# A two-block network on one core: the recurrence's steps get an order per engine

### Which function is being tuned?

```python
def hgrn2_chunk_scan(q, k, v, logf, s0):
    b = jnp.cumsum(logf, axis=3)                      # within each chunk
    b_ref = b[:, :, :, CHUNK // 2:CHUNK // 2 + 1]
    b_last = b[:, :, :, -1:]
    qe = q * jnp.exp(b - b_ref)
    ke = k * jnp.exp(b_ref - b)
    scores = jnp.einsum('bhnik,bhnjk->bhnij', qe, ke)
    scores = jnp.where(mask, scores, 0.0)
    o_intra = jnp.einsum('bhnij,bhnjv->bhniv', scores, v)
    kv = jnp.einsum('bhnjk,bhnjv->bhnkv', k * jnp.exp(b_last - b), v)
    decay = jnp.exp(b_last[:, :, :, 0])
    def step(s, inp):                                 # state from chunk to chunk
        dcy, u = inp
        return dcy[..., None] * s + u, s
    s_final, s_start = lax.scan(step, s0, (decay, kv))
    o_inter = jnp.einsum('bhnik,bhnkv->bhniv', q * jnp.exp(b), s_start)
    return o_intra + o_inter, s_final
    ...

def hgrn2_mixer(h_ctx, h_lat, w_in, lb, g_gain, w_out, need_ctx):
    q, zf_fwd, zf_bwd, v, g = jnp.split(h @ w_in, 5, axis=-1)
    q = silu(q)
    f = lb[d] + (1.0 - lb[d]) * sigmoid(zf)           # per direction d
    logf, k = log(f), 1.0 - f
    ...                                               # both directions, summed
    o = rmsnorm_2(o, g_gain)
    return (o * silu(g)) @ w_out
```

### What does the change do?

The recurrence's order comes from `timed` in place of `scheduled`. Each stream has a fixed number of microseconds by which it is preferred (380 for the turning) or held back (-300 for the odd heads' gates). TensorE, VectorE and ScalarE then run through lists of their own (`by3`), and a semaphore's expected count is taken from the list of the engine that raises it. GpSimd follows the simulated end times. Weights are planned, and banks numbered, in the order in which the steps begin in the simulation. The turning step is cut in two: `chan` (transposes, gain and shift, rounding to the high part) and `clow` (the low part by VectorE), which comes one step later.

```diff
         def channel_steps():
-            for k in range(KT):
-                yield ("chan", "c", k)
+            def turned(g):
+                for k in range(KT):
+                    yield ("chan", g, k)
+                    if k:
+                        yield ("clow", g, k - 1)
+                yield ("clow", g, KT - 1)
+
+            yield from turned("c")
             yield ("done", "context")
             for g in range(NB):
-                for k in range(KT):
-                    yield ("chan", g, k)
+                yield from turned(g)
                 yield ("done", ("hidden", g))
...
             if kind == "chan":
-                return [("chan", step[2] % 2)], [("PE", 0.4), ("DVE", 1.4), ("ACT", 0.6)]
+                return [("chan", step[2] % 2)], [("PE", 0.4), ("DVE", 0.7), ("ACT", 0.6)]
+            if kind == "clow":
+                return [("chan", step[2] % 2)], [("DVE", 0.7)]
...
             if kind == "ws":
-                return [("w", *hg_weights(step))], [("ACT", 1.1), ("DVE", 1.2)]
+                return [("w", *hg_weights(step)), "split"], [("ACT", 1.1), ("DVE", 1.2)]
...
-                "score": lambda: (reads("qe", "k"), [("PE", 0.8), ("DVE", 0.8)]),
+                "score": lambda: (reads("qe", "k") + has(("scores", at)), [("PE", 0.8), ("DVE", 0.8)]),
...
-                "o": lambda: (has("o") + reads("b", "v", ("states", at)), [("PE", 2.4), ("DVE" if step[2] else "ACT", 0.7)]),
+                "o": lambda: (has("o", ("scores", at)) + reads("b", "v", ("states", at)), [("PE", 2.4), ("DVE" if step[2] else "ACT", 0.7)]),
...
-        order3 = scheduled([channel_steps(), recurrence_steps(0), recurrence_steps(1), gate_steps(0), gate_steps(1),
-                            projection_steps(0), projection_steps(1)], model3, BANKS3, 8, lambda left, since: since, weights3, 2)
-        nth3, first3, q_at = numbered(order3, BANKS3, q_at)
+        streams3, ahead3 = zip(
+            (channel_steps(), 380), (recurrence_steps(0), 80), (recurrence_steps(1), 0), (gate_steps(0), 0),
+            (gate_steps(1), -300), (projection_steps(0), 220), (projection_steps(1), 50))
+        by3, at3 = timed(streams3, model3, BANKS3, 8, weights3, 2, 0.0, ahead3)
+        order3 = list(at3)
+        _, first3, q_at = numbered(order3, BANKS3, q_at)
+
+        on_vector, on_scalar = (numbered(by3[e], {})[0] for e in ("DVE", "ACT"))
+        pool3 = sorted((s for s in order3 if s[0] in ("o", "gate")), key=lambda s: at3[s][1])
...
-            for step in order3:
+            for step in by3["PE"]:
...
-            for step in order3:
+            for step in pool3:
...
-            for step in order3:
+            for step in by3["DVE"]:
                 kind, n = step[0], first3[step]
                 if kind == "chan":
                     src, high, low, gain, shift, _ = channel_of(step)
-                    u = nth3[step]
+                    u = on_vector[step]
                     mid = otile[u % 2][:, 0:len(src) * P]
+                    if u >= 2:
+                        v.wait_ge(h_low, H2 + u - 1)
                     v.wait_ge(*Q.full(n))
                     v.e.tensor_scalar(mid, Q.ap(n)[:, 0:len(src) * P], gain, shift, ALU.mult, ALU.add).then_inc(Q.empty(n), 1)
+                    continue
+                if kind == "clow":
+                    src, high, low, *_ = channel_of(step)
+                    u = on_vector[step]
                     v.wait_ge(h_high, H2 + u + 1)
-                    v.e.tensor_tensor(low, mid, high.bitcast(F32), ALU.subtract).then_inc(h_low, 1)
+                    v.e.tensor_tensor(low, otile[u % 2][:, 0:len(src) * P], high.bitcast(F32), ALU.subtract).then_inc(h_low, 1)
                     continue
...
-            for step in order3:
+            for step in by3["ACT"]:
```

More of the change, by code:

```diff
@@ L2110, in hgrn_tensor @@
                 elif kind == "ckt":
-                    t.wait_ge(ckd_out, nth3["cend", h, step[2]] + 1)
+                    t.wait_ge(ckd_out, on_vector["cend", h, step[2]] + 1)
                     turns(n, ctile[0][part], (0, 1))
                 elif kind == "kt":
-                    t.wait_ge(kd_out, nth3["end", h, step[2]] + 1)
+                    t.wait_ge(kd_out, on_vector["end", h, step[2]] + 1)
                     turns(n, tile["lf"], range(4 * step[3], 4 * step[3] + 4))
@@ L2134, in hgrn_tensor @@
                 elif kind == "score":
-                    t.wait_ge(ke_out, nth3["qe2", h, step[2]] + 1)
+                    t.wait_ge(ke_out, on_vector["qe2", h, step[2]] + 1)
                     t.wait_ge(*Q.free(n))
@@ L2151, in hgrn_tensor @@
                     t.wait_ge(*q_out("score", h, d, g))
-                    t.wait_ge(qb_out, nth3["qe3", h, d] + 1)
+                    t.wait_ge(qb_out, on_vector["qe3", h, d] + 1)
                     t.wait_ge(*q_out("vt", h, g))
@@ L2164, in hgrn_tensor @@
                 elif kind == "osum":
-                    t.wait_ge(o_sq, 4 + nth3["osq", h] + 1)
+                    t.wait_ge(o_sq, 4 + on_scalar["osq", h] + 1)
                     for g in range(NB):
@@ L2171, in build @@
         cleared = {}
-        for s in order3:
+        for s in pool3:
             if s[0] == "o" and (s[1] < 6 or s[2] == 0):
@@ L2271, in hgrn_vector @@
                     at = tile["q"][:, bank_cols(step[2])]
-                    v.wait_ge(q_sig, nth3[step] + 1)
+                    v.wait_ge(q_sig, on_scalar[step] + 1)
                     v.e.tensor_tensor(at, at, Q.ap(n), ALU.mult).then_inc(Q.empty(n), 1)
@@ L2284, in hgrn_vector @@
                         both_banks(v, q_full, "cprod", *earlier(h, d))
-                    run(clf, cb, CTX, d, (clf_out, nth3["cforget", h, d] + 1), nth3[step], cb_out, cend_in)
+                    run(clf, cb, CTX, d, (clf_out, on_scalar["cforget", h, d] + 1), on_vector[step], cb_out, cend_in)
                 elif kind == "cend":
-                    to_end(clf, ck, CTX, (cend_out, nth3["crun", h, step[2]] + 1), ckd_out)
+                    to_end(clf, ck, CTX, (cend_out, on_scalar["crun", h, step[2]] + 1), ckd_out)
                 elif kind == "run":
@@ L2291, in hgrn_vector @@
                         v.wait_ge(*q_full(*tail_of(*earlier(h, d))[1]))
-                    run(tile["lf"], tile["b"], SEQ, d, (lf_out, nth3["forget", h, d] + 1), nth3[step], b_out, end_in)
+                    run(tile["lf"], tile["b"], SEQ, d, (lf_out, on_scalar["forget", h, d] + 1), on_vector[step], b_out, end_in)
                 elif kind == "end":
-                    to_end(tile["lf"], tile["k"], SEQ, (end_out, nth3["run", h, step[2]] + 1), kd_out)
+                    to_end(tile["lf"], tile["k"], SEQ, (end_out, on_scalar["run", h, step[2]] + 1), kd_out)
                 elif kind == "cprod":
                     d = step[2]
-                    v.wait_ge(cdec_out, nth3["crun", h, d] + 1)
+                    v.wait_ge(cdec_out, on_scalar["crun", h, d] + 1)
                     way = range(CCH) if d == 0 else range(CCH - 1, -1, -1)
@@ L2322, in hgrn_vector @@
                 elif kind == "qe2":
-                    m = nth3["qe1", h, step[2]]
+                    m = on_scalar["qe1", h, step[2]]
                     lf, k, q, qe = (tile[x] for x in ("lf", "k", "q", "qe"))
@@ L2331, in hgrn_vector @@
                 elif kind == "qe3":
-                    v.wait_ge(b_exp, nth3[step] + 1)
+                    v.wait_ge(b_exp, on_scalar[step] + 1)
                     v.e.tensor_tensor(tile["b"], tile["b"], tile["q"], ALU.mult).then_inc(qb_out, 1)
@@ L2345, in hgrn_vector @@
                         v.wait_ge(*q_full("o", *earlier(h, d), g))
-                    v.wait_ge(dec_out, nth3["run", h, d] + 1)
+                    v.wait_ge(dec_out, on_scalar["run", h, d] + 1)
                     if g == d:
@@ L2372, in hgrn_vector @@
                 elif kind == "onorm":
-                    v.wait_ge(o_rs, 8 + 2 * nth3["osum", h] + 2)
+                    v.wait_ge(o_rs, 8 + 2 * on_scalar["osum", h] + 2)
                     v.e.scalar_tensor_tensor(out=otile[part], in0=otile[part], scalar=col("gnorm"), in1=tile["qe"],
@@ L2377, in hgrn_vector @@
                     at = tile["qe"][:, bank_cols(step[2])]
-                    v.wait_ge(g_sig, nth3[step] + 1)
+                    v.wait_ge(g_sig, on_scalar[step] + 1)
                     v.e.tensor_tensor(at, at, Q.ap(n), ALU.mult).then_inc(Q.empty(n), 1)
                 elif kind == "gate":
-                    v.wait_ge(o_norm, nth3["onorm", h] + 1)
+                    v.wait_ge(o_norm, on_vector["onorm", h] + 1)
                     for g in range(NB):
@@ L2413, in hgrn_scalar @@
                     _, high, *_ = channel_of(step)
-                    u = nth3[step]
+                    u = on_scalar[step]
                     if step[1:] == (1, 0):
@@ L2457, in hgrn_scalar @@
                     if h >= 2:
-                        a.wait_ge(qb_out, nth3["qe3", h - 2, 1] + 1)
+                        a.wait_ge(qb_out, on_vector["qe3", h - 2, 1] + 1)
```

(16 more changed lines are left out.)

### What does the profiler show before the change?

The page is one execution under the profiler, slowest core; times in us unless marked ns, Lnnn a source line. Parts: engine busy times, 40 slices in busy tenths (PEclk is TensorE's granted clock), DMA queues, the critical chain, the costliest instruction groups (busy, mean ns, idle before and its releaser), DMA issues.

```text
span 3269.8 us, 38224 instructions
## 1 busy us (share of the span) xinstructions
PE 2807.6 (86%) x15940; PEld 2199.6 (67%) x15940; DVE 1762.7 (54%) x2701; ACT 1113.3 (34%) x1739; POOL 77.2 (2%) x142
## 2 busy tenths in 40 slices
PE   5999989989798868488798797797785999999995
PEld 3777767777577733367577576686435888888884
DVE  3114337887888832426526436345125666776675
ACT  5222223454555512434324334334112222222222
POOL 0000010000000000000000000000000000000000
PEclk8999989999899989689899898897896999999998
DMA  5232233231102031000010010000300111111111
GB/s 221 71 116 97 77 123 117 82 113 59 45 2 72 1 154 63 20 26 20 26 39 14 26 39 20 33 33 14 122 32 13 52 55 49 39 52 55 49 33 52
DMA packets 52155, 190.36 MB, mean 58 GB/s; under 512 B 5776, under 2 KB 6160, under 8 KB 51984
## 3 DMA queue, kind: packets, MB, share of 16 engines
q1 hardware_dynamic: 44640, 161.18, 14.2%
q0 software_dynamic: 7344, 26.74, 2.0%
HBM read 156.96 MB, written 30.93 MB: 57 GB/s over the span
## 4 chain that ended last, share of the span: by engine, by line
PE 76%; DVE 12%; ACT 6%; issue 2%; DMA 2%; SPq 0%; POOL 0%; POOLq 0%; DVEq 0%; ACTq 0%
PE bank L430 74%; DVE z L1424 1%; PE bank L1203 1%; DMA w<-w_ada 1%; PE bank L2071 1%; DVE w_r L2260 1%; DVE states_hi L2360 1%; DVE X L2230 1%; DVE z L1415 1%; DMA ow<-w_out 0%; ACT L423 0%; DVE ot L2253 0%; DVE z L1430 0%; ACT z L1604 0%; PE bank L1053 0%
## 5 line engine op out<-in xcount | busy, mean ns | idle before, releaser
L430 PE MATMUL bank<-X_r,wp 128*128 128x512 f32 x1408 | 435.5, 391 | 0.0
L430 PEld LDWEIGHTS bank<-X_r,wp 128*128 128x128 f32 x1408 | 265.7, 189 | 55.5
L430 PE MATMUL bank<-h_low,wh 128*128 128x512 f32 x640 | 262.5, 410 | 23.9 <-DVE w_r L2260 23.9
L430 PE MATMUL bank<-hT_low,wp 128*128 128x512 f32 x704 | 275.6, 391 | 6.7 <-DVE hT_low L2735 6.7
L430 PE MATMUL bank<-h_high_r,w_r 128*128 128x512 f32 x640 | 254.9, 398 | 0.0
L430 PE MATMUL bank<-h_high_r,wh 128*128 128x512 f32 x640 | 254.5, 398 | 0.0
L430 PE MATMUL bank<-wd,fa 128*128 128x512 f32 x1056 | 243.2, 391 | 10.6 <-issue 9.0
L1728 DVE TENSOR_TENSOR prod<-bank,rows 128x512 f32<-128x512 f32 x208 | 142.5, 685 | 178.8 <-PE bank L430 178.8
L430 PEld LDWEIGHTS bank<-wd,fa 128*128 128x128 f32 x1056 | 199.0, 189 | 53.2 <-issue 9.4
L430 PE MATMUL bank<-h_low,w 128*128 128x512 f32 x528 | 210.9, 399 | 4.4 <-DVE w_r L1252 4.4
L430 PE MATMUL bank<-h_high,w 128*128 128x512 f32 x528 | 209.7, 397 | 0.0
(11 more groups left out here) (440 smaller groups left out, 5247.2 us busy)
## 6 DMA issues: line engine op xcount, KB each, us to landing
w<-w_ada SPq DMA_DIRECT2D x60, 512.0 KB, 5.1
w<-w_up SPq DMA_DIRECT2D x44, 512.0 KB, 3.6
w<-w_hg SPq DMA_DIRECT2D x40, 512.0 KB, 3.3
w<-w_in SPq DMA_DIRECT2D x33, 512.0 KB, 3.4
ahead_kept<-ahead POOLq DMA_DIRECT2D x29, 512.0 KB, 3.5
w<-w_down SPq DMA_DIRECT2D x22, 512.0 KB, 3.3
raw<-ahead_kept SPq DMA_DIRECT2D x9, 512.0 KB, 3.8
mixT<-mix_kept SPq DMA_DIRECT2D x8, 512.0 KB, 7.1
```

The lines of the kernel that those rows point to most:

```text
L430: return t.e.matmul(o, lhsT, rhs, start=start, stop=stop, skip_group_check=True)
```

### How long did it take before?

| | |
|---|---|
| time, median of 3 runs | 3270.47 us (3269.62 to 3273.6) |
| the profiled execution's own time | 3271.84 us |
| its span in the profile | 3269.8 us |
| mean granted TensorE clock | 0.922 |
| TensorE matmul busy (PE) | 2807.6 us, 86% |
| VectorE busy (DVE) | 1762.7 us, 54% |
| ScalarE busy (ACT) | 1113.3 us, 34% |

### Faster or slower?

The edit saved 5.2% of the run time.

| | before | after |
|---|---|---|
| time, median | 3272.03 us (3269.62 to 3280.07) | 3101.84 us (3097.39 to 3107.44) |
| ratio after/before, 95% interval | | 0.948 (0.9462 to 0.9498) |
| profiled execution: span | 3269.8 us | 3101.2 us |
| mean granted TensorE clock | 0.922 | 0.946 |
| TensorE busy | 2807.6 us | 2766.1 us |

The account below looks back on a forecast made before the run. The prediction took the recurrence to run at TensorE's pace, with idle holes because all engines share one step order. Waits 46 us net, clock about 10 and turning 4 made 60: 3270 - 60 = 3210 us, between 3165 and 3258.

Parts of the forecast that it names:

- What bounds the stage: Recurrence, about 1365 to 2317 us: no engine fills it; it runs at TensorE's pace, with TensorE idle in between.
- half of TensorE's four longest kinds of waits goes, and 35 us come back: TensorE in the recurrence: of 162.3 us of waits 81 go, some 35 come back as new waits, 46 net.
- The reason behind that step: VectorE in the recurrence: with an order per engine the weight split goes ahead of the key chain, and projections fill TensorE's hole.
- the sum: Gains forecast for the recurrence: 46 us net of waits, about 10 of clock, 4 of turning; together 60 us.
- The clock: TensorE's granted clock in the recurrence, mean 0.895 over some 800 busy us: a rise by 0.011, worth about 10 us.
- The turning: Turning in two parts lets VectorE start a bank while ScalarE copies: an estimate of 4 us over 24 steps.
- The way to a slower time: Shifts hold back a stream; the 10 us score wait comes for both heads in four periods: 40 us more, 3310; slower: 0.12.

### Why was the prediction wrong?

It said faster, 3210 us, from 3165 to 3258; the kernel takes 3101.84 us. Direction and place were right, the size was not: 60 us forecast, 170 measured.

**What bounds the stage.** That the recurrence runs at TensorE's pace with holes, and that filling them shortens the kernel, held: TensorE's idle time in the stage fell from 211.7 to 86.3 us and its busy time by 38.6, the stage became 164.0 us shorter, and the profiled span 168.6.

**The step that failed: half of TensorE's four longest kinds of waits goes, and 35 us come back.** The forecast was 162.3 us of waits (for the split weights, the context's keys, the scaled keys and the states), 81 gone, 35 back as new waits, 46 net. Measured, those waits shrank to 50.1 us, 112 less; and nothing came back on balance, as all other idle time of the stage went from 49.4 to 36.2 us. The net was 125.4 us in place of 46. Neither the half nor the 35 us was carried by a row.

**The reason behind that step was the larger miss.** The gain was put down to the order per engine: a weight split could pass the key chain on VectorE. By itself that is worth only 41.6 us (3228.93 us with an order per engine and TensorE's sequence still from the old scheduler, though not quite the old one), and part of the time only moved, to a wait on the context's keys that grew from 41.5 to 73.2 us. The new choice of stream with its shifts, all engines in one common order, was worth 76.6 us (3193.96 us). Both together give 170, so about 50 us exist only when they meet: 41.6 + 76.6 = 118.2. Behind the first projection the two took 41.6 and 35.7 us off the stage one by one, and 122.8 together; the other 39.2 us of the new choice lie at the stage's start. **The main cause is therefore that TensorE gets another sequence, in which the even and the odd heads lie further apart (81 us between VectorE's norm of a head and that of the next, before 40), and that ScalarE and VectorE can follow it in orders of their own.** The forecast read the shifts only as a risk. They are worth 69 us (3171.3 us with all at zero), and they pay by setting the two sets of heads apart. With all at zero the sets ran 2.5 us apart. With the same shift for both sets they ran 3.1 us apart, and that kernel took 3216.34 us, 114 more than the change. Both sets then come to their VectorE-heavy steps at once; one 50 us stretch had VectorE busy for 42.7 and TensorE for 33.3, where in the change VectorE had 37.6 at most and TensorE 42.9 at least in the stretches from 1500 to 2100 us. As the shifts of recurrences, gates and projections were levelled in one kernel, the 114 us are those of all three together; their shares stay open, and so does how much the new choice of stream gives with neither shifts nor orders per engine.

**Which engine's order.** The forecast spoke of VectorE alone. One common order for ScalarE and VectorE, with TensorE's sequence as in the change, cost 92 us. With ScalarE alone put back into the common order the kernel took 3159.25 us, 57 more than the change: ScalarE rounded weights behind copies that waited for TensorE, and the split's wait for it was 90.6 us instead of 23.4. VectorE's own order accounts for the other 35, taken where ScalarE keeps the common one.

**The start of the stage was not in the sum.** Before, all 24 turnings went ahead of the first projection, 54.5 us in which TensorE was busy for 16.5. The new choice starts the context's projection behind the first turnings, after 13.3 us. That is 41.2 us of the 164.0 (29.5 of it idle time), and it needs neither the shifts (13.3 us with all at zero) nor an order per engine (15.3 us in the common order). The scheduler of before always took the stream whose last step lay furthest back; the new one takes the step that can start soonest in the simulation, and among equals the stream with the most work left.

**The clock.** A rise by 0.011 worth 10 us was forecast; it rose from 0.88 to 0.94 in the part behind the first projection, and TensorE's busy time in the stage fell by 38.6 us. The direction was right, the size was not. The rise was too small even for the forecast's own rows: between the two stretches that it read, one with 73.3 us busy in 100 at a clock of 0.82 and one with 94.1 at 0.97, the 46 us of idle time that it took off would by an estimate raise the clock by 0.03, which is worth about 28 us. In the kernel after, a stretch with 97.8 us busy had 1.00. The chip's two levels are 1.2 and 2.4 GHz, so 1.00 is the upper one throughout and 0.82 a mean over both. The Trainium skill, "TensorE: Matmul & The Clock Gate", section "HAM oscillation — how this bites in real kernels", tells of idle gaps that bring the slower clock back; these rows agree with it.

**The turning.** 4 us were forecast for cutting the turning step in two parts; the kernel with the turning whole took 3109.03 us, 7 more, with overlapping intervals, and the stage in the two profiles differs by 1.0 us. No gain of it is shown.

**The way to a slower time**, that the shifts hold a stream back so that the wait for the scaled keys comes for both heads of a pair, did not come in the change. Shifts can cost time: the same ones without the distance between the sets were 45 us slower than none. There the wait for the scaled keys came eight times in place of four, 41.7 us in all, but every time for an even head, so that the path told in the forecast is not shown.

### What carries over to other kernels?

Where several streams share the engines in order, look first at the order on the engine that bounds the stage and at whether like phases of two streams collide; set such phases apart (about half a period here, worth 114 us against none; no kernel was made to find the best distance), then let each other engine follow in its own order. A new sequence in one common order, and orders per engine with the old choice, each gave less than half of what both gave together here. When only the waits of one kind are freed, read where the next wait lands before counting them as gain.

### What was unexpected of the hardware?

The faster kernel changes ScalarE's function tables more often: 103 loads in the stage behind the first projection instead of 75, each 1283 ns, some 36 us more work (28 x 1.283), and its busy time there grew from 359.3 to 405.6 us (in a window that holds some turnings more). The kernel was faster nonetheless; ScalarE is busy for only half of the stage. The count of loads alone does not tell the time here: with ScalarE in the common order it was 97 and the kernel 57 us slower, with all shifts at zero 59 and the kernel 69 us slower. A switch looks like this in ScalarE's timeline of the kernel after (start, length, line, operation):

```profile
1612.64 0.40 ACT L2514 ACTIVATE prod<-prod 128x256 f32<-128x256 f32 x1
1613.06 1.28 ACT L2489 ACT_TABLE_LOAD   x1
1614.36 0.39 ACT L2489 ACTIVATE prod<-bank 128x256 f32<-128x256 f32 x1
```

From the end of one activation, 1613.04, to the start of the next, 1614.36, a switch cost 1.32 us. The Trainium skill, "ScalarE: Activation LUTs", section "What ACT_TABLE_LOAD costs", has the same 1283 ns for the load and adds a drain, about 2.66 us in all; these rows show no such drain, and the measurement decides here. The same page, section "Table sets: the hidden batching unit", says to batch activations by set; in this kernel an order with 28 switches more was the faster one. No run here changes the number of switches alone, so what batching by itself would give stays open.
